# A decoder trunk with a mixture of experts: two experts in the body of TensorE's loop

## The diff under test

TensorE's inner loop goes over four pairs in place of eight experts, and its body holds the code of a pass twice. The numbers of the steps, which the other engines wait for, are kept as they were: the marks of the first of the two are put back, and the count is set back by one pass. The loops of the other engines stay as they are.

```diff
             with pe.Fori(0, rounds) as r:
-                with pe.Fori(0, NE) as e:
-                    expert(r * NE + e)
-            step["per_expert"] = count[0] - base
+                with pe.Fori(0, NE // 2) as pair:
+                    expert(r * NE + pair * 2)
+                    step["per_expert"] = count[0] - base
+                    marked = dict(step)
+                    expert(r * NE + pair * 2 + 1)
+                    step.update(marked)
+                    count[0] -= step["per_expert"]
```

## The computation

```python
def swiglu(u, w_gate_up, w_down):
    g, up = jnp.split(u @ w_gate_up, 2, axis=-1)
    return (jax.nn.silu(g) * up) @ w_down

gate = jnp.sum(jax.nn.one_hot(top_i, N_EXPERTS) * top_p[..., None], axis=1)
for ex in range(N_EXPERTS):                      # 8 experts
    y = y + gate[:, ex:ex + 1] * swiglu(tok, w_gate_up[ex], w_down[ex])
    # w_gate_up[ex]: 1024 x 7168, w_down[ex]: 3584 x 1024, float32
```

## Baseline

| what | value |
|---|---|
| time, median of three runs | 1463.09 us (1460.69 to 1464.1) |
| the profiled execution, its own time | 1459.51 us |
| its span in the profile | 1457.7 us |
| granted TensorE clock, mean | 0.985 of full speed |
| TensorE busy with matmuls | 1393.3 us, 96% of the span |
| VectorE, ScalarE, GpSimd busy | 399.9, 360.5, 95.6 us |
| read from HBM | 426.27 MB |
| expert stage | from 509.3 us to about 1444 us of the span |

### Its profile

How to read it: one execution, slowest core, us unless ns; L and a number is a source line. 1 busy time by engine, 2 the same in 40 slices (tenths; PEclk the granted TensorE clock), 3 DMA queues, 4 the chain that set the end, 5 groups by cost and what they waited for, 6 DMA issues and landing times.

```text
span 1457.7 us, 29037 instructions
## 1 busy us (share of the span) xinstructions
PE 1393.3 (96%) x12614; PEld 783.0 (54%) x12614; DVE 399.9 (27%) x729; ACT 360.5 (25%) x683; POOL 95.6 (7%) x124
## 2 busy tenths in 40 slices
PE   8989999999898999989999999989999999999997
PEld 7988999998787734334334333323432332333332
DVE  7786756634976400000000000000100000000002
ACT  7875534434687300000000000000000000000001
POOL 3003600001300110000000000000000000000300
PEclk9999999999999899999999999999999999999999
DMA  9446997453132699999999999989998999999980
GB/s 293 148 118 197 379 377 254 149 188 109 63 128 91 271 343 417 417 359 402 402 355 408 393 374 404 386 345 397 385 395 334 399 400 351 404 398 360 409 353 30
DMA packets 135522, 451.37 MB, mean 310 GB/s; under 512 B 9168, under 2 KB 78032, under 8 KB 106720
## 3 DMA queue, kind: packets, MB, share of 16 engines
q1 hardware_dynamic: 129456, 427.87, 77.4%
q0 software_dynamic: 5936, 21.50, 3.8%
HBM read 426.27 MB, written 23.07 MB: 308 GB/s over the span
## 4 chain that ended last, share of the span: by engine, by line
PE 85%; DVE 5%; ACT 3%; DMA 3%; issue 3%; SPq 0%; DVEq 0%; ACTq 0%
PE bank L847 40%; PE bank L830 20%; PE bank L483 7%; PE bank L484 7%; PE bank L485 7%; DMA raw<-in_f_w_gate_up 2%; PE bank L814 2%; DVE w_lo L1508 1%; ACT w_hi L1130 1%; PE bank L675 1%; DVE rstd L1528 1%; DMA raw<-in_a_w_in 0%; PE bank L822 0%; DVE xc L1656 0%; PE bank L771 0%
## 5 line engine op out<-in xcount | busy, mean ns | idle before, releaser
L847 PE MATMUL bank<-ring,x_T 128*32 128x512 f32 (+1 forms) x6144 | 589.9, 545 | 25.4 <-issue 24.5
L847 PEld LDWEIGHTS bank<-ring,x_T 128*32 128x32 f32 x6144 | 218.7, 111 | 388.5 <-issue 386.6
L830 PE MATMUL bank<-ring,eT 128*32 128x512 f32 x2688 | 293.2, 593 | 0.0
L483 PE MATMUL bank<-u_hi,w_hi 128*128 128x272 f32 (+2 forms) x632 | 184.2, 291 | 7.6 <-DVE u_lo L1563 5.1
L830 PEld LDWEIGHTS bank<-ring,eT 128*32 128x32 f32 x2688 | 85.7, 110 | 191.6 <-issue 189.8
L484 PE MATMUL bank<-u_lo,w_hi 128*128 128x272 f32 (+2 forms) x632 | 182.1, 288 | 0.0
L485 PE MATMUL bank<-u_hi,w_lo 128*128 128x272 f32 (+2 forms) x632 | 182.0, 288 | 0.0
L1951 DVE TENSOR_TENSOR e_h<-bank,e_silu 128x512 f32<-128x512 f32 (+1 forms) x48 | 27.0, 618 | 562.6 <-PE bank L847 562.6
L1508 DVE TENSOR_TENSOR w_lo<-raw,w_hi 128x2048 fp32r<-128x2048 f32 (+7 forms) x89 | 143.9, 1639 | 104.4 <-ACT w_hi L1130 104.1
L1130 ACT CAST w_hi<-raw 128x2048 fp32r<-128x2048 f32 (+7 forms) x89 | 117.9, 1352 | 56.4 <-PE bank L485 42.0
L483 PEld LDWEIGHTS bank<-u_hi,w_hi 128*128 128x128 f32 (+1 forms) x632 | 118.8, 188 | 12.1 <-issue 5.0
(11 more groups left out here) (291 smaller groups left out, 1160.8 us busy)
## 6 DMA issues: line engine op xcount, KB each, us to landing
ring<-in_m_w_gate_up SPq DMA_DIRECT2D x128, 1024.0 KB, 7.3
ring<-in_m_w_down SPq DMA_DIRECT2D x112, 1024.0 KB, 8.8
ring<-in_m_w_gate_up SPq DMA_DIRECT2D x128, 768.0 KB, 8.9
raw<-in_f_w_gate_up SPq DMA_DIRECT2D x24, 1024.0 KB, 11.6
raw<-in_f_w_down SPq DMA_DIRECT2D x12, 1024.0 KB, 5.1
raw<-in_a_w_in SPq DMA_DIRECT2D x10, 1024.0 KB, 8.3
x_slots<-blank POOLq DMA_DIRECT2D x19, 512.0 KB, 15.2
y_slots<-blank POOLq DMA_DIRECT2D x13, 512.0 KB, 31.0
```

The lines of the kernel that those rows point to most:

```text
L483: nc.tensor.matmul(o, a[0], b[0], start=start, stop=False)
L830: return nc.tensor.matmul(strip(q, t, NT), eT[u][:, bank, P * i + GROUP * at:P * i + GROUP * at + GROUP], w[:, n, :], start=start, stop=stop)
L847: last = nc.tensor.matmul(strip(q + 3 * (kind == "up"), t, width), x_T[:, part, group(g)], w[:, width * n:width * n + width], start=(part ...
```

## Expected

TensorE was taken to bound the kernel over the experts, working 108 to 112 of every 112 us. Four returns removed: 1463.1 - 14.0 = 1449.1 us; prediction 1449.5 us, range 1446.0 to 1456.0 us.

## Measured

The kernel now needs 1.5% less time.

| | before | after |
|---|---|---|
| time, median | 1463.59 us (4 runs, 1460.69 to 1465.88) | 1441.84 us (4 runs, 1437.59 to 1446.52) |
| the profiled execution | 1459.51 us | 1437.59 us |
| its span | 1457.7 us | 1435.8 us |
| granted TensorE clock, mean | 0.985 | 0.993 |
| packets of instruction code | 114 | 106 |

The ratio is 0.9853, with a 95% interval of 0.9817 to 0.9889: the kernel became 21.75 us faster by the medians, 16 to 27 us by the interval. The prediction had 14.0 us and a range that began at 1446.0 us, so the direction was right and the size too small.

What follows compares the result with a forecast made beforehand.

Steps and rivals of the forecast that it cites:

- seven pauses of 3.5 us on average: TensorE's idle times before an expert's first gate matmul, 24.5 us in all, each taken as one return to the loop's top.
- The feared 9 us for a return over a longer body: Strongest opposing case: three returns left at 9 us each, 27 us idle for 24.5, kernel near 1466 us; no separate chance.
- the second pass's waits on computed registers: Opposing case: the second expert's waits in the body, each on a computed register value, delay TensorE; no separate size or chance.
- The small part that the prediction gave back to the loads: Weight loads over the experts: expected to hold, perhaps with a little of the gain given back; no separate size stated.
- a pass of 114.6 us without its pause: One expert without the gap, about 114.6 us, against its 44.0 MB of loads: 114.4 us at about 385 GB/s, 106 at 417.
- 4 x 3.5 = 14.0 us: Idle time at TensorE's inner loop expected to go, as two experts per body leave three of seven returns.
- the pause of 4.03 us: One of two idle times the chain shows between an expert's last down-projection matmul and the next one's first gate matmul.

## Afterwards

### Why the prediction was right in its direction and wrong in its size

**The main cause.** Each return of TensorE's loop to its top stopped TensorE for 2.1 to 4.3 us and, in 11 of 16 cases, left it at a clock of 0.50 to 0.66 for the 3.8 us behind the stop, and the change takes away four of seven such returns. Going by medians, with seven returns the kernel took 1464.1 us, with three 1441.84 us, and with none (all eight passes in one body) 1425.55 us: 5.6 us for each of the first four returns and 5.4 us for each of the last three. Four returns at that price are 22 us, which is the measured gain of 21.75 us, where 14.0 us had been forecast. Within the scatter of the runs the price per return is the same whether the body is one pass long or two.

**What was right.** The prediction read seven pauses of 3.5 us on average as seven returns; three were left, 9.5 us, so 15.0 us of pauses went where 14.0 us were forecast. The feared 9 us for a return over a longer body did not come: the three left paused 3.2 us on average. Between the two passes of the body there is no pause, so neither the second pass's waits on computed registers nor its code holds anything up: with no return at all, 71 packets of code came in over a stage in which TensorE was busy for 900.87 of 901.00 us. The loads followed: with no return at all the stage drew 388 GB/s, within the 417 GB/s that had been seen, and TensorE never waited for a weight. The small part that the prediction gave back to the loads does not show. The prediction had weighed the loads against a pass of 114.6 us without its pause; such a pass took 112.6 us, since the 114.6 us still held a stretch of low clock, and the loads held even so.

**The step that failed** is "I take each idle time as the price of one return, 24.5 / 7 = 3.5 us on average", and with it the sum "4 x 3.5 = 14.0 us". The idle time is only the first part of the price, which measured 5.4 to 5.6 us in all. Behind four of the seven pauses TensorE ran at a clock of 0.50 to 0.62 for 3.8 us, a term that the sum put at nothing. The trace of the kernel before had shown it: behind the pause of 4.03 us the prediction had 46.97 us for 432 matmuls, and used the line only as proof that no gap stood among them. The same 432 matmuls take 45.07 us where no pause comes first, 45.28 us behind a pause that left the clock alone, and 46.8 to 48.1 us behind one that did not; the granted clock right behind such pauses was 0.50 to 0.66. In the profiled execution of the kernel before, this added 9.1 us to seven returns, 1.3 us each.

**The rest of the gap.** By medians a return costs 5.4 to 5.6 us, by the one profiled execution 3.5 + 1.3 = 4.8 us. That execution, with a mean clock of 0.985 and 1459.5 us, was one of the lighter ones, as 13 other runs of the same kernel had clocks of 0.978 to 0.988, median 0.982, and a median time of 1464.1 us. The kernel without any return held 0.991 to 0.994. An estimate from these means: 0.992 against 0.982 is 0.010 of 1464 us, about 15 us over seven returns or 2.1 us each, and 3.5 + 2.1 = 5.6 us. That the missing 0.6 to 0.8 us per return is clock too is argued from these means, each rounded to 0.001 (1.5 us), and not read from a second trace.

**What was not the change.** In the two profiled executions 3.2 us of the difference fell ahead of the experts, which began at 509.25 us before and at 506.03 us after. In six profiled executions of kernels that are alike up to there, the experts began between 506.0 and 511.7 us, the kernel without any return among the latest at 511.1 us and still the fastest. So this is most likely scatter.

**Where the pause comes from.** In the kernel without returns, which has the code of eight passes in a row, the expert stage fetched 71 packets of 16 KB, some nine for each pass. The kernel before has the code of one pass and fetched 86 packets in that stage, so the body was fetched anew in every pass. A packet of code stands at each of the 16 returns in the four profiled kernels with full loads: it started between 0.8 us ahead of the pause's start and 1.4 us behind it, and the matmuls began 2.8 to 3.4 us after it. Three measurements more bear on it. With seven returns, three and none the core fetched 114, 106 and 99 packets of code, two or a little more for each return. A short branch between the two passes left the time at 1440.7 us against 1441.8 us, with no pause and no packet more. And with the ring's loads cut to a sliver, the seven pauses shrank from 24.5 us to 9.4 us, as the packet started 2.16 us sooner on average; in the kernel before it shares DMA engines that were 96 to 100% busy in the stretches of the expert stage. So the likely reading is that TensorE waits at a return until the code at the loop's top has arrived, and that the loads hold that fetch back.

**The clock fell behind a pause without a branch too.** With TensorE made to wait for 3.1 us between the two passes of the body, with no branch there, the kernel took 1457.85 us, 16.0 us more than the change alone, for 12.4 us of pauses, and behind one of these four pauses the granted clock was 0.50, behind the others 1.00. Where a short branch stood in that place and no pause, all four passes behind it took 45.07 us. So a pause can do it with no branch, and the short branch with no pause did not; that a return over a long body adds to the odds is neither shown nor excluded (11 of 16 such returns were followed by slowed matmuls).

### What to carry to other kernels

When a loop body is so long that its code is fetched anew in every pass (here some nine packets of 16 KB for each pass), and the DMA queues are full (here 96 to 100% busy), count the returns of the bounding engine. Here each cost TensorE 5 to 6 us and not the 3.5 us of idle time alone. Unroll until none is left: here that took the median from 1441.84 us to 1425.55 us. How long a body may grow before it costs something was not measured. When pricing a pause of TensorE, compare the stretch right behind it with the same matmuls where no pause came first, and look at the granted clock there. And where a profiled execution lies at the low end of its kernel's times, a cost that varies between executions is read too small from it.

### What the runs showed of the hardware that was not expected

- At these lengths a pause's length does not decide whether the clock falls. Over four profiled kernels with full loads, 12 of 20 pauses of 2.1 to 4.3 us were followed by slowed matmuls. A pause of 2.11 us was, ones of 3.59 and 4.01 us were not. Of seven pauses of 1.1 to 1.7 us none was.
- The spread of times may grow with the returns, but this is not shown: 13 runs with seven returns span 13.3 us, four runs with three span 8.9 us, and four runs with none span 3.0 us, yet with the short branches, also three returns, four runs span only 1.4 us.
- The fall through at the end of the loop shows no pause of its own: in the kernel before, TensorE went on 0.78 us behind the eighth pass, and that was a wait for ScalarE.
